# Hybrid decoder layer on eight cores: where and when the output projection of blocks 1 to 3 is computed

## What was changed

- During the attention's second half, beside tiles 91 to 145, TensorE computes the output projection of blocks 1 to 3 (12 slabs of 128 positions) in 24 halves of 8 matmuls each, into PSUM bank 7. Two tiles later VectorE adds ALPHA * x to each half in an `xe` buffer and takes the half's row sum (`esum`). SyncE loads the 12 slabs of x into three `xe` buffers and stores the finished sums to the DRAM scratch `presum`.
- The output projection's weights are loaded once for this, into `woe`, and block 0 uses them too. The loads of V for head pairs 2 and 3 stand between these loads and stores in SyncE's queue.
- In the blocks, the output projection and `add1` for blocks 1 to 3 are gone; `load_x` reads `presum` there, and VectorE adds the two half sums (128x1). Gate weights are loaded before block 0 and stay in `wog` for three blocks; from block 3 on the buffers take turns as before. The first loads of `ring` and of `p` wait for block 0's output projection.
- Four pairs of semaphores are merged into one each, and one scratch tile (`junk0`) moves.

```diff
@@ -143,6 +143,7 @@
     rope_scr = nc.dram_tensor("rope_scr", [3, 8, S], F32).ap()
+    presum = nc.dram_tensor("presum", [12 * 128, D], F32).ap()
@@ -207,6 +208,9 @@
     ones = sb("ones", [128, 64], BF16, 223 * KB)
+    woe = [sb("woe%d" % i, [128, D], BF16, 185 * KB + 2 * KB * i) for i in range(8)]
+    xe = [sb("xe%d" % i, [128, D], F32, (201, 8, 12)[i] * KB) for i in range(3)]
+    esum = sb("esum", [128, 12, 2], F32, 223 * KB + 256)
     mfar = sb("mfar", [128, 2, 2, 128], BF16, 217 * KB)
...
@@ -423,6 +430,9 @@
     EARLY_WO = {LAST + 7 + 4 * tt + hf: (tt, hf) for tt in range(4) for hf in range(2)}
+    HALF_WO = {NHALF + 15 + 47 * n // 20: n for n in range(24)}
+    HALF_ADD = {q + 2: n for q, n in HALF_WO.items()}
+    assert len(HALF_WO) == 24 and max(HALF_WO) < LAST
     EARLY_ADD = {LAST + 12 + 4 * tt: tt for tt in range(4)}
@@ -442,10 +452,14 @@
     def wo_round(w):
-        return 0 if w <= 1 else 2 * (w - 1)
+        return 2 * (w - 3)
     def gate_round(w):
-        return 2 * min(w, NW - 2) + 1
+        return 1 if w < 3 else 2 * min(w, NW - 2) - 3
+
+    def wo_count(w):
+
+        return 4 * (w - 3) if w else 0
@@ -652,16 +666,30 @@
             for k in range(8):
-                if hf == 0:
+                if hf == 0 and w:
                     pe.wait_ge(s_wog[k], 16 * (wo_round(w) + 1))
                 ins = pe.matmul(ps[:, bank + hf, :], lhsT=CC[:, k, 128 * i:128 * (i + 1)],
-                                rhs=wog[k][:, 512 * hf:512 * (hf + 1)], start=(k == 0), stop=(k == 7))
+                                rhs=(wog if w else woe)[k][:, 512 * hf:512 * (hf + 1)], start=(k == 0), stop=(k == 7))
             if hf:
 ...
             wo_part(w, tt, bank, 1)
+
+        def early_half(n):
+
+            i, hf = 4 + n // 2, n % 2
+            if n:
+                pe.wait_ge(s_ea, n)
+            else:
+                pe.wait_ge(s_norm, 16)
+            for k in range(8):
+                if n == 0:
+                    pe.wait_ge(s_wog[k], 16)
+                ins = pe.matmul(ps[:, 7, :], lhsT=CC[:, k, 128 * i:128 * (i + 1)],
+                                rhs=woe[k][:, 512 * hf:512 * (hf + 1)], start=(k == 0), stop=(k == 7))
+            ins.then_inc(s_ew, 1)
@@ -674,10 +702,13 @@
                 begun += 1
+            if q in HALF_WO:
+                early_half(HALF_WO[q])
             if q in EARLY_WO:
 ...
                     if tt == 0:
+                        pe.wait_ge(s_ea, 24)
                         pe.wait_ge(s_norm, 28)
...
@@ -781,7 +811,7 @@
                         gate(w - 1, tt, 4)
-                if w < NW - 1:
+                if 3 <= w < NW - 1:
                     if f in WO:
...
@@ -1209,13 +1237,27 @@
             dve.wait_ge(s_x[w % 2][tt], 16 * (w // 2 + 1))
-            dve.wait_ge(s_wo, 4 * w + tt + 1)
+            dve.wait_ge(s_wo, wo_count(w) + tt + 1)
             dve.scalar_tensor_tensor(out=halves(x1[:, tt, :]), in0=halves(x1[:, tt, :]), scalar=ALPHA,
 ...
             late(n)
+        def half_add(n):
+            t, hf = n // 2, n % 2
+            half = slice(512 * hf, 512 * (hf + 1))
+            dve.wait_ge(s_ew, n + 1)
+            dve.wait_ge(s_xe[t % 3], 16 * (t // 3 + 1))
+            dve.scalar_tensor_tensor(out=xe[t % 3][:, half], in0=xe[t % 3][:, half], scalar=ALPHA, in1=ps[:, 7, :],
+                                     op0=ALU.mult, op1=ALU.add, accum_out=esum[:, t, hf:hf + 1]).then_inc(s_ea, 1)
+
+        def sum_halves(w, tt):
+
+            t = 4 * (w - 1) + tt
+            dve.wait_ge(s_x[w % 2][tt], 16 * (w // 2 + 1))
+            dve.tensor_tensor(out=sum_of(0, w, tt), in0=esum[:, t, 0:1], in1=esum[:, t, 1:2], op=ALU.add).then_inc(s_x1a, 1)
+
         dve.wait_ge(s_mfar, 16)
@@ -1226,6 +1268,8 @@
                     attn_out(q - lag)
+            if q in HALF_ADD:
+                half_add(HALF_ADD[q])
             if q in EARLY_ADD:
...
@@ -1292,7 +1336,10 @@
                 if w < NW - 1 and f - 1 in WO:
-                    add1(w + 1, WO.index(f - 1), 4)
+                    if w < 3:
+                        sum_halves(w + 1, WO.index(f - 1))
+                    else:
+                        add1(w + 1, WO.index(f - 1), 4)
                 dve.wait_ge(s_ab, n + 1)
@@ -1447,6 +1494,7 @@
         pool.wait_ge(s_norm, 32)
+        pool.wait_ge(s_wo, 4)
         load_p(0)
...
@@ -1607,14 +1655,33 @@
         load_values(1, 0)
-        for hp in range(1, 4):
-            sp.wait_ge(s_acc, 4 * (3 + hp))
-            load_values(1, hp)
+        sp.wait_ge(s_acc, 16)
+        load_values(1, 1)
+        for i in range(4):
+            sp.wait_ge(s_tape[i], 32)
+        for k in range(8):
+            sp.dma_start(out=woe[k][:], in_=tape[k]).then_inc(s_wog[k], 16)
+
+        def load_xe(t):
+            sp.dma_start(out=xe[t % 3][:], in_=x_d[128 * (4 + t):128 * (5 + t), :]).then_inc(s_xe[t % 3], 16)
+
+        for t in range(3):
+            load_xe(t)
+        for t in range(12):
+            if t in (4, 9):
+                sp.wait_ge(s_acc, 20 if t == 4 else 24)
+                load_values(1, 2 if t == 4 else 3)
+            sp.wait_ge(s_ea, 2 * (t + 1))
+            sp.dma_start(out=presum[128 * t:128 * (t + 1), :], in_=xe[t % 3][:]).then_inc(s_es[t % 3], 16)
+            if t + 3 < 12:
+                sp.wait_ge(s_es[t % 3], 16 * (t // 3 + 1))
+                load_xe(t + 3)
 ...
             i = 4 * w + tt
-            sp.dma_start(out=x1s[w % 2][:, tt, :], in_=x_d[128 * i:128 * (i + 1), :]).then_inc(s_x[w % 2][tt], 16)
+            src = presum[128 * (i - 4):128 * (i - 3), :] if 1 <= w <= 3 else x_d[128 * i:128 * (i + 1), :]
+            sp.dma_start(out=x1s[w % 2][:, tt, :], in_=src).then_inc(s_x[w % 2][tt], 16)
@@ -1623,11 +1690,10 @@
             for k in range(8):
-                if w:
-                    if k < 7:
-                        sp.wait_ge(s_wgu, 7 * (w - 1) + k + 1)
-                    else:
-                        sp.wait_ge(s_gp, 4 * w)
+                if k < 7:
+                    sp.wait_ge(s_wgu, 7 * (w - 1) + k + 1)
+                else:
+                    sp.wait_ge(s_gp, 4 * w)
                 sp.dma_start(out=wog[k][:], in_=tape[k]).then_inc(s_wog[k], 16)
@@ -1658,7 +1724,6 @@
             sp.wait_ge(s_tape[i], 16 * (NCHUNK // 4))
-        load_wo(0)
         load_x(0, 0)
@@ -1667,12 +1732,17 @@
         for k in range(2):
-            sp.dma_start(out=wple[k][:], in_=tape[82 + k]).then_inc(s_wple[k], 16)
+            sp.dma_start(out=wple[k][:], in_=tape[82 + k]).then_inc(s_wple, 16)
         sp.wait_ge(s_norm, 32)
+        sp.wait_ge(s_wo, 4)
         for m in range(NR):
 ...
         sp.wait_ge(s_mv[0], 4)
+        for k in range(8):
+            load_wg(k)
+        for i in range(3):
+            sp.wait_ge(s_es[i], 16 * 4)
         for tt in range(4):
@@ -1701,16 +1771,16 @@
                         load_x(w + 1, tt)
-                    if f == 10:
+                    if f == 10 and w >= 3:
                         load_wo(w)
 ...
-                if f % 4 == 2 and f < 32 and w < NW - 1:
+                if f % 4 == 2 and f < 32 and 3 <= w < NW - 1:
                     if f == 2:
-                        sp.wait_ge(s_wo, 4 * (w + 2))
+                        sp.wait_ge(s_wo, wo_count(w + 1) + 4)
                     load_wg(f // 4)
```

More of the change, by code:

```diff
@@ L221, in build @@
     xb = [sb("xb%d" % i, [128, D], BF16, 8 * KB + 2 * KB * i) for i in range(2)]
-    junk = [sb("junk%d" % i, [128, D], BF16, (186, 209)[i] * KB) for i in range(2)]
+    junk = [sb("junk%d" % i, [128, D], BF16, (140, 209)[i] * KB) for i in range(2)]
     abuf = [sb("abuf%d" % i, [128, 520], F32, 211 * KB + 2080 * i) for i in range(2)]
@@ L230, in sem @@
         return nc.alloc_semaphore(name)
-    s_idf, s_masks, s_invf = (sem(n) for n in ("idf_in", "masks_in", "invf_in"))
+    s_idf, s_masks = (sem(n) for n in ("idf_in", "masks_in"))
     s_mfar = sem("masks_far_in")
     s_wsf, s_lz, s_bs = sem("wsf_in"), sem("z_params_in"), sem("bs_in")
-    s_pos, s_rr, s_sin = (sem(n) for n in ("pos_in", "rr_made", "sin_done"))
+    s_pos, s_rr, s_sin = (sem(n) for n in ("pos_and_invf_in", "rr_made", "sin_done"))
     s_rsc, s_tab = sem("rope_out"), sem("rope_in")
@@ L262, in build @@
     s_lnp, s_bpl = sem("lnp_in"), sem("bpl_in")
-    s_cw, s_cb, s_halo0 = (sem(n) for n in ("cw_in", "cb_in", "halo_zero"))
+    s_cwb, s_halo0 = (sem(n) for n in ("cw_and_cb_in", "halo_zero"))
     s_ring = [sem("ring_in%d" % i) for i in range(NR)]
     s_wog = [sem("wog_in%d" % i) for i in range(8)]
-    s_wple = [sem("wple_in%d" % i) for i in range(2)]
+    s_wple = sem("wple_in")
+    s_xe = [sem("early_x_in%d" % i) for i in range(3)]
+    s_es = [sem("early_sum_out%d" % i) for i in range(3)]
+    s_ew, s_ea = sem("early_half_done"), sem("early_half_added")
     s_x = [[sem("x_in%d_%d" % (i, tt)) for tt in range(4)] for i in range(2)]
@@ L757, in pe_program @@
             transposes(0, tt, 0, TRB[tt])
-        pe.wait_ge(s_wple[0], 16)
```

(18 more changed lines are left out.)

## The program it belongs to

```python
h    = x @ w_in                        # q | k | v of 8 heads, u | z of 8 groups, 64 wide each
attn = dilated_attention(q, k, v)      # (window, dilation) = (128,1), (512,4), (2048,16)
gm   = gelu(u) * (w_s (lower triangle) @ layernorm(gelu(z)) + b_s)      # chunks of 128
mix  = concatenate([attn, gm], axis=-1) @ w_o                           # 1024 x 1024
x    = layernorm(ALPHA * x + mix)                                       # LN1
a    = causal_dwconv3(x @ w_ff_a)
x    = layernorm(ALPHA * x + (gelu(a) * (x @ w_ff_b)) @ w_ff_down)      # LN2, 1024 -> 2816 -> 1024
x    = layernorm(ALPHA * x + sigmoid(x @ w_ple_gate + b) * (p @ w_ple_in))  # LN3
```

## Where the time went without the edit

| | before |
|---|---|
| median of 3 runs | 1872.45 us |
| lowest, highest | 1862.31, 1941.08 us |
| profiled execution: its own time | 1865.69 us |
| its span (core 5) | 1864.1 us |
| spans of the eight cores | 1834.8 to 1864.1 us |
| PE, DVE, ACT busy over the span | 91%, 61%, 45% |
| chain that ended last | PE 60%, DMA 12%, DVE 10%, issue 8%, ACT 6% |
| output projection, all 8 blocks (L657 on PE, 512 matmuls) | 118.4 us busy |
| HBM read, written | 325.63 MB, 51.77 MB |

### Profiler output for the unedited kernel

How to read it: one execution, slowest core, us unless ns; L and a number is a source line. 1 busy time by engine, 2 the same in 40 slices (tenths; PEclk the granted TensorE clock), 3 DMA queues, 4 the chain that set the end, 5 groups by cost and what they waited for, 6 DMA issues and landing times.

```text
span 1864.1 us, 35850 instructions; the slowest of 8 cores (1834.8 to 1864.1 us)
## 1 busy us (share of the span) xinstructions
PE 1688.0 (91%) x11208; PEld 790.8 (42%) x11208; DVE 1135.9 (61%) x1502; ACT 848.1 (45%) x1537; POOL 228.5 (12%) x477
## 2 busy tenths in 40 slices
PE   3997999877878899999999999999999999999993
PEld 1443444434554444444444444444444434444441
DVE  2873455646554566478288378468558738837736
ACT  3521335435876554355255255345445525525512
POOL 2432210000110101101001001101010100100001
PEclk9998999989788899999999999999999999999997
DMA  9697867576876446776967967877876786795551
GB/s 266 112 131 132 133 162 152 123 158 142 146 157 191 146 138 175 238 217 161 286 157 203 257 184 222 217 221 210 218 227 217 180 249 193 179 282 151 158 175 45
DMA packets 258085, 340.75 MB, mean 183 GB/s; under 512 B 111856, under 2 KB 139760, under 8 KB 256432
## 3 DMA queue, kind: packets, MB, share of 16 engines
q1 hardware_dynamic: 233808, 298.11, 55.4%
q0 software_dynamic: 11360, 33.00, 12.6%
q10 hardware_dynamic: 12736, 7.34, 1.4%
HBM read 325.63 MB, written 51.77 MB: 202 GB/s over the span
## 4 chain that ended last, share of the span: by engine, by line
PE 60%; DMA 12%; DVE 10%; issue 8%; ACT 6%; SPq 2%; POOL 1%; DVEq 0%; ACTq 0%; POOLq 0%
PE ps L731 23%; PE ps L742 12%; PE ps L705 5%; DMA tape<-wch 5%; PE ps L476 4%; PE ps L657 4%; DMA ring<-tape 3%; PE ps L560 2%; PE ps L472 2%; PE ps L580 2%; PE ps L621 2%; DVE cacc L1298 2%; PE ps L601 2%; DVE cacc L1301 1%; ACT abuf L986 1%
## 5 line engine op out<-in xcount | busy, mean ns | idle before, releaser
L731 PE MATMUL ps<-CC,ring 128*128 128x512 bf16 x2816 | 629.8, 381 | 19.6 <-DVE gT L1318 9.2
L731 PEld LDWEIGHTS ps<-CC,ring 128*128 128x128 bf16 x2816 | 274.7, 98 | 360.9 <-issue 37.7
L742 PE MATMUL ps<-ring,gT 128*128 128x512 bf16 x1408 | 310.7, 379 | 8.6 <-DMA ring<-tape 7.9
L996 ACT ACTIVATE cacc<-cacc 128x512 f32<-128x512 f32 x176 | 110.9, 630 | 312.5 <-DVE cacc L1301 312.5
L742 PEld LDWEIGHTS ps<-ring,gT 128*128 128x128 bf16 x1408 | 135.2, 98 | 181.6 <-issue 26.6
L1298 DVE SCALAR_TENSOR_TENSOR cacc<-abuf,cwb,cacc 128x512 f32<-128x512 f32 x176 | 131.9, 749 | 112.1 <-ACT cacc L989 111.9
L902 ACT ACTIVATE junk<-x,mvr 128x1024 bf16<-128x1024 f32 x96 | 109.6, 1141 | 197.8 <-POOL mvr L1431 197.8
L1318 DVE TENSOR_TENSOR gT<-cacc,ps 128x512 bf16<-128x512 f32 x176 | 120.5, 684 | 72.4 <-ACT cacc L996 64.7
L927 ACT ACTIVATE PT<-ps 128x1024 bf16<-128x1024 f32 (+1 forms) x124 | 122.5, 1012 | 72.0 <-PE ps L560 71.6
L986 ACT COPY abuf<-ps 128x512 f32<-128x512 f32 x176 | 101.8, 578 | 112.7 <-PE ps L731 112.7
L1244 DVE SCALAR_TENSOR_TENSOR x<-x,ps 128x1024 f32<-128x1024 f32 x32 | 37.8, 1219 | 182.7 <-PE ps L742 182.7
(11 more groups left out here) (140 smaller groups left out, 1884.7 us busy)
## 6 DMA issues: line engine op xcount, KB each, us to landing
ring<-tape SPq DMA_DIRECT2D x648, 256.0 KB, 3.9
wog<-tape SPq DMA_DIRECT2D x112, 256.0 KB, 5.7
tape<-wch POOLq DMA_DIRECT2D x84, 256.0 KB, 5.7
x<-x SPq DMA_DIRECT2D x32, 512.0 KB, 5.3
out<-x SPq DMA_DIRECT2D x32, 512.0 KB, 3.1
stage<-xT SPq DMA_DIRECT2D x14, 512.0 KB, 15.5
qkscr<-qst SPq DMA_DIRECT2D x40, 128.0 KB, 4.5
CC<-qkscr SPq DMA_DIRECT2D x8, 512.0 KB, 6.3
```

The costliest lines, as they stand in the source:

```text
L731: ins = pe.matmul(ps[:, 2 * half + f % 2, :], lhsT=ring[m % NR][:, 128 * kc:128 * (kc + 1)], rhs=CC[:, kc, 512 * w:512 * (w + 1)], start=( ...
L742: ins = pe.matmul(ps[:, down_bank(tt) + hf, :], lhsT=gT[:, f, 128 * tt:128 * (tt + 1)], rhs=ring[m % NR][:, 512 * hf:512 * (hf + 1)], star ...
```

## Timing with the edit

The edit cost 1.0% of the run time.

| | before | after |
|---|---|---|
| median of 5 runs | 1872.45 us | 1888.45 us |
| lowest | 1862.31 us | 1886.52 us |
| spans of the eight cores, mean | 1850.0 us | 1867.4 us |
| HBM read, written (profile) | 325.63 MB, 51.77 MB | 323.53 MB, 58.06 MB |

The ratio is 1.0103, 95% interval 1.0064 to 1.0142: the kernel became about 1% slower. Three stretches cut the span. They are read from three start times, averaged over the eight cores of each profile: that of the last input projection that reads `CC`, that of the first `up` matmul and that of the last one. The very last projections read another buffer and start 30 us after that first mark in both kernels, so the middle stretch holds them too.

A forecast was written before the change was run, and what follows sets the result against it. The prediction took TensorE to bound the eight blocks almost alone. Its terms, -44 + 4 + 26 - 7 + 5 = -16 us from 1868 us, gave 1852 us, between 1828 and 1882 us.

The forecast's parts named there:

- TensorE bounds the eight blocks almost alone: Blocks: 192 output-projection matmuls, holding TensorE 43.4 us, leave the path, worth about -44 us.
- LN1's passes: Blocks, steps losing 3.6 us of matmuls: VectorE still has two passes of 1.28 us each; 4 us given back.
- The attention's second half grows by 26 us: Tiles 91 to 145: 44 us of added TensorE work, less 12 us filled idle time and 6 us from the clock.
- filled idle time: Attention's second half: of about 15 us of TensorE idle time, 12 us filled by the added matmuls.
- a higher clock: Attention's second half: denser TensorE work raises the granted clock in part, worth 6 us.
- New DMA traffic: Attention's second half: 6 MB of x in and 6 MB of sums out make V or x slabs late, +5 us.
- the wait of 7.6 us: Before block 0: the wait for the output projection's weights goes, since they are there early, -7 us.
- The strongest way to the other side: Attention's second half: DMA saturates, TensorE stalls, clock near 0.8; stage grows 65 us or more, kernel about 1890 us.

## Review

### Why the prediction was wrong

The forecast was 1852 us, from 1868; the measured time is 1888.45 us, 1% slower than before (ratio 1.0103), outside the range of 1828 to 1882 us. The main cause of the outcome is that the blocks did not give back the time of the matmuls that left them: 43.4 us of matmuls went and the blocks became 13.2 us shorter. That meets a bill of 39.6 us in the attention's second half, where 24 us had been forecast in all.

**"TensorE bounds the eight blocks almost alone", so the 192 matmuls are worth about 44 us there, less 4.** This step failed. With the blocks' side of the change alone, and nothing paid for it in the attention, the blocks fell by 13.6 us, from 1132.5 to 1118.9. TensorE looked like the limit since it was 97% busy there (135.99 of 140 us, 860 to 1000 us of the kernel before), but a second limit lay just under it. A step of `up` is also a loop through two engines. These are ScalarE rows of the kernel after on core 5, one step long (start us, us), and VectorE's of the same step:

```profile
690.39 0.63 ACT L1025 ACTIVATE cacc<-cacc 128x512 f32<-128x512 f32 x1 [1.72 <-DVE cacc L1348]
690.93 0.18 ACT L1013 COPY abuf<-halo 128x2 f32<-128x2 f32 x1
691.01 0.58 ACT L1015 COPY abuf<-ps 128x512 f32<-128x512 f32 x1
691.49 0.78 ACT L1018 ACTIVATE cacc<-ps,cwb 128x512 f32<-128x512 f32 x1
...
694.07 0.63 ACT L1025 ACTIVATE cacc<-cacc 128x512 f32<-128x512 f32 x1 [1.72 <-DVE cacc L1348]
```

```profile
692.37 0.75 DVE L1345 SCALAR_TENSOR_TENSOR cacc<-abuf,cwb,cacc 128x512 f32<-128x512 f32 x1 [0.49 <-ACT cacc L1018]
693.22 0.75 DVE L1348 SCALAR_TENSOR_TENSOR cacc<-abuf,cwb,cacc 128x512 f32<-128x512 f32 x1
```

GELU of one step (L1025), then the copy and the first tap of the convolution of the next on ScalarE (L1015, L1018), then two taps on VectorE, then the next GELU: from 690.39 to 694.07 is 3.68 us, and TensorE's 16 matmuls of a step take 3.45 us. Each engine shows idle time, and the loop is full. LN1's squares and casts on ScalarE (1.13 and 1.03 us) and its passes on VectorE (2 x 1.28 us) stand inside that loop in steps 13 to 18. Before, the projection's 3.45 us of matmuls in the same steps ran over them; 22 steps of 3.68 us are 81 us, and block 0's `up` stretch took 94.8 us before and 90.0 us after. The arithmetic was tested on the chip (core 5). With LN1 on 64 columns the stretch fell to 84.8 us, and with the two taps on 128 of 512 columns as well to 78.7 us, close to TensorE's own 75.9 us (22 steps of 3.45). The same two cuts took blocks 1 and 2 from 105.0 to 99.2 and to 93.5 us on the quickest cores. So three blocks could have given 13.8 us each (four times the 3.45 us of 16 matmuls), and gave 4.8, 3.7 and 2.9 us (core 5, blocks 0 to 2). The prediction did name LN1's passes, but priced them at 4 us in all; the whole give-back was 30 us.

**The attention's second half grows by 26 us for the added matmuls, of which 12 us is filled idle time and 6 us a higher clock.** This held only with the slab traffic away. With all matmuls and adds, but only three slabs loaded, nothing stored, and the weights loaded early, the stage was 234.3 us, 20.7 above before, where 26 less the forecast 7 for the weights' wait is 19. On the mean of cores 4 to 7 TensorE was busy 34 us longer there, for 44 us of added matmuls, its idle time fell from 44 to 30 us and the mean clock rose from 0.88 to 0.94. In the change as it is, neither term came: the busy time grew by 41 us, the idle time fell by 3 us (to 41) and the clock rose to 0.90. What the clock alone is worth in us was not separated. The Trainium skill, Perfetto Trace Analysis, section "Matmul Optimizations", says that the engine scales its power with use, so that matmuls should run back to back in batches. This case's trace agrees: with three slabs only, the clock stood at 1.00 where TensorE was busy 20.00 of 20 us (480 to 560 us of core 5), and with one matmul of eight and all slabs it stood at 0.63 where TensorE was busy 3.41 of 20 us.

**"New DMA traffic ... I charge 5 us for late V or x slabs", and "the wait of 7.6 us ... goes".** This term was mis-sized too. In the slowest core VectorE waited 26.2 us for x slabs, and TensorE 10.7 us for the projection's weights, so that wait moved and did not go. Taking the slab loads and stores away, with the weights ahead of the V load, took 16.9 us off the stage with all matmuls, and 31.3 us with one matmul in eight. With the slabs in place, 7/8 of the early matmuls (38 us) could go and the stage moved by 0.9 us, since the waits for slabs took their place (35.9 us instead of 20.4 on core 5; in that profile the cores' clock was lower, and by an estimate from its longer blocks the stage may be 5 us too long). So the slab traffic is the limit of the changed stage, near 250 us (245 by that estimate) with or without the matmuls, and the added matmuls are a second limit, at 234 us, under it; with both away the stage was 219.0 us. Reordering the queue so that weights and the first slabs go ahead of the V loads moved it by 0.6 us. What stays open is whether the slabs are late because of the bytes or because of the hand-over in the queue, where each buffer is stored, landed (6.3 us median), then loaded (7.1 us) with SyncE standing in between; no run separated the two. The DMA engines' mean share over the stage was 0.68 to 0.75 on the eight cores (0.64 to 0.68 before), which is short of full. The Trainium skill, DMA: Bandwidth & Descriptors, section "Specifications", asks for at least 512 B in a transfer for line rate. One DMA of each V load, of 544 KB, moves rows of 256 B, and the trace agrees in kind: in the kernel after on core 5 it took 11.7 us to land, a V load of 512 KB in longer rows 8.3 us and an x slab of 512 KB 6.2 us.

**The strongest way to the other side (DMA saturates, the stage grows by 65 us, 1890 us in all).** The total came out near it by luck, by another way. The slabs did come late, but the stage grew by 39.6 us, the clock over it was 0.90 on the mean, and the DMA engines' share stayed at 0.75 or less. The missing gain in the blocks did the rest, and the prediction held no rival for that.

The sum, with measured terms: blocks -13.2 in the place of -40, attention +39.6 in the place of +24 (26 - 7 + 5). That is +26 us; the medians differ by 16 us and the mean spans by 17.4, since the stretch before the attention's second half, which nothing of the change touches, came out 9 us shorter in the profile of the kernel after. That stretch differs by up to 15 us between kernels that are the same there, so these 9 us are not credited to the change.

### What to carry to other kernels

Before moving work off an engine that is 95% busy, compute the period of the loop that the other engines run in the same steps, operation by operation from the timeline, and ask which of their work the moved matmuls had been covering; the gain ends at that period, however little each of those engines is busy. Where work is moved beside a stage that lives on DMA queues, count the round trips of its buffers, not only its bytes. And when a stage does not react to taking away one suspect, take away the other and then both: here 7/8 of the added matmuls alone were worth 0.9 us, the slab traffic alone 16.9 us, and both 32.2 us.

### What the runs showed of the hardware

- The granted clock was lowest around the stretches in which TensorE stood idle: 0.74 where it was busy 10.76 us of 20 (kernel after, core 0, 560 to 580 us) and 0.63 at 3.41 us (one matmul of eight, core 5, 520 to 540 us), against 1.00 at 20.00 us (three slabs only, 480 to 560 us). The busy time of the same 20 us does not settle it: in the kernel before 17.00 us stood at 0.74 and 17.91 us at 1.00. Over the attention's second half, cores 4 to 7, the mean was 0.84 with one matmul of eight and all slabs, and 0.94 with all matmuls and three slabs: a stage that stalls on DMA pays at the clock too.
- Matmuls taken away next to DMA waits were worth next to nothing: 168 of 192 were left out (38 us) and the stage changed from 251.2 to 250.3 us.
- SyncE spent 17 us (540 to 557 us, kernel after, core 0) on issuing one V load of eight DMAs among the slab transfers; all later entries of that queue stood behind it.
